# A head's values turned to tokens by VectorE in 32 by 32 blocks, in the recurrence of a streaming trunk

## What was changed

VectorE turns the values with 12 `transpose` instructions a head, each of 32 partitions by three 32 by 32 blocks, straight from `vfm` to `vtok`. TensorE's three transposes and ScalarE's copy are gone, with the semaphore between them. In the loop the new work stands in VectorE's list between `squares_rest` and the split of chunk 7, in the last trip after `far_operands`. TensorE waits for `v_tok` in `updates`.

```diff
--- before.py
+++ after.py
@@ -378,7 +378,7 @@
         t1 = yt[:, 2, :]
 
         names = ["scaled", "exps", "clamped", "logs", "sigmoids", "fgates", "queries", "gates", "logf", "decays", "ends_exp", "diffs",
-                 "diffs_exp", "odd_ready", "ke_ready", "pairs_ready", "v_turned", "v_tok", "k_turned", "k_tok", "levels_done",
+                 "diffs_exp", "odd_ready", "ke_ready", "pairs_ready", "v_tok", "k_turned", "k_tok", "levels_done",
                  "att_ready", "updates", "first_state", "second_state", "states", "zeroed", "o_raw", "o_squared", "o_sq_hi", "o_sq_lo", "o_summed", "o_logs", "o_rstd", "o_scaled",
                  "o_ready", "o_hi", "o_done", "s_loaded", "s_stored", "lb_ready"]
         S = {n: sem("h_" + n) for n in names}
@@ -428,7 +428,7 @@
         def values_out(act, r):
             act.wait_ge(chunk_done, last_chunk(IN, r, 2))
             if past_first(r):
-                act.wait_ge(S["v_turned"], r)
+                act.wait_ge(S["v_tok"], r)
             act.activation(vfm[:], psum[2][:, 0:T], ACT.Copy).then_inc(evacuated, 1)
 
         def gates_out(act, r):
@@ -470,10 +470,6 @@
             for n, out in enumerate((a["o_hp"], a["o_hs"])):
                 act.dma_start(out[bass.ds(t, 1), :, :].rearrange("h k v -> k (h v)"), s_new[:, n, :])\
                     .then_inc(S["s_stored"], 16)
-
-        def values_by_token(act, r):
-            act.wait_ge(S["v_turned"], r + 1)
-            act.activation(vtok[0:BL, :, :], TR[0:BL, 0:3 * P], ACT.Copy).then_inc(S["v_tok"], 1)
 
         def decay_exps(act, r):
             act.wait_ge(S["decays"], r + 1)
@@ -529,7 +525,6 @@
                 states_out(act, t)
                 state_load(act, t + 1)
             if main:
-                values_by_token(act, r)
                 decay_exps(act, r)
             hi(7)
             if main:
@@ -731,6 +725,8 @@
                 differences(dve, r)
             if tail:
                 squares_rest(dve, t)
+            if main:
+                values_by_token(dve, r)
             lo(7)
             if main:
                 decayed_queries(dve, r)
@@ -761,7 +757,7 @@
             decayed_keys(dve, r)
             near_operands(dve, r)
             far_operands(dve, r)
-            dve.wait_ge(S["o_raw"], t + 1)
+            values_by_token(dve, r)
             decayed_queries(dve, r)
             out_scaled(dve, t)
             silu_gate(dve, r)
@@ -776,15 +772,19 @@
             out_scaled(dve, r)
             out_rest(dve, r)
 
-        def turn_values(pe, r):
-            pe.wait_ge(S["scaled"], 4 * r + 3)
+        def values_by_token(dve, r):
+
+            dve.wait_ge(S["scaled"], 4 * r + 3)
             if past_first(r):
-                pe.wait_ge(S["k_tok"], r)
-            for n in range(NB):
-                tr = pe.transpose(TR[0:BL, n * P:(n + 1) * P], vfm[:, n * BL:(n + 1) * BL], ident[:])
-            tr.then_inc(S["v_turned"], 1)
+                dve.wait_ge(S["o_raw"], r)
+            for q in range(P // 32):
+                cols = vfm[32 * q:32 * q + 32, :].rearrange("p (b s m) -> p b s m", b=NB, m=32)
+                for i in range(SUBS):
+                    z = dve.transpose(vtok[32 * i:32 * i + 32, :, 32 * q:32 * q + 32], cols[:, :, i, :])
+            z.then_inc(S["v_tok"], 1)
 
         def updates(pe, t, su=SU):
+            pe.wait_ge(S["v_tok"], t + 1)
             for n in range(NB + 1):
                 up = pe.matmul(su[:, n * P:(n + 1) * P], ktok[0:BL, n, :], vtok[0:BL, min(n, NB - 1), :], start=True, stop=True)
             up.then_inc(S["updates"], 1)
@@ -812,7 +812,8 @@
 
         def turn_keys(pe, r):
             pe.wait_ge(S["ke_ready"], r + 1)
-            pe.wait_ge(S["v_tok"], r + 1)
+            if past_first(r):
+                pe.wait_ge(S["k_tok"], r)
             for n in range(NB):
                 tr = pe.transpose(TR[0:BL, n * P:(n + 1) * P], ke[:, n * BL:(n + 1) * BL], ident[:])
             tr.then_inc(S["k_turned"], 1)
@@ -843,8 +844,6 @@
                 pe.wait_ge(S["k_tok"], t + 1)
                 pe.wait_ge(S["att_ready"], t + 1)
                 updates(pe, t)
-            if main:
-                turn_values(pe, r)
             mm(3)
             if tail:
                 head_outputs(pe, t)
```

## The program it belongs to

```python
q, f, i, g = jnp.split(h @ w_in, 4, axis=-1)
v = heads(i, HG_DV)                                   # 256 + 32 tokens x 128 a head
o = o + jnp.einsum('bhitu,bhiuv->bhitv', a_diag, vs)  # scores times values
o = o.reshape(B, H, C, -1) + jnp.einsum('bhck,bhkv->bhcv', q * jnp.exp(b), S)
S_new = jnp.exp(b_last)[..., None] * S + jnp.einsum(
    'bhck,bhcv->bhkv', k * jnp.exp(b_last[:, :, None] - b), v)
```

## The kernel as it stood

| what | value |
|---|---|
| time, median of 3 | 2688.05 us (2688.02 to 2688.28) |
| the profiled execution's own time | 2687.86 us |
| its span | 2686.0 us |
| TensorE (PE) busy | 2656.1 us, 99% |
| VectorE (DVE) busy | 1764.7 us, 66% |
| ScalarE (ACT) busy | 1300.7 us, 48% |
| L784 PE, transposes of values | 48, median 271 ns, 45.3 to 506.9 us |
| L476 ACT, copy of values | 16, median 488 ns, 48.2 to 520.9 us |
| granted TensorE clock | 0.998 |

### Profiler output for the unedited kernel

One profiled execution on the slowest core, in us unless ns is written; L12 is line 12 of the kernel. 1 busy time (PEld: TensorE's weight loads), 2 busy tenths in 40 slices (PEclk: granted clock), 3 DMA queues, 4 the chain that ended last, 5 costly groups with the idle time before them and its releaser, 6 DMA issues.

```text
span 2686.0 us, 55267 instructions
## 1 busy us (share of the span) xinstructions
PE 2656.1 (99%) x19742; PEld 2634.8 (98%) x19742; DVE 1764.7 (66%) x2908; ACT 1300.7 (48%) x2173; POOL 407.1 (15%) x792
## 2 busy tenths in 40 slices
PE   9999999999999999999999999999999999999997
PEld 9999999999999999999999999999999999999997
DVE  7888888848776534676645855548767535767644
ACT  6565666545444433444444566545444333444443
POOL 2111111101322100222200000002222101222200
PEclk9999999999999999999999999999999999999999
DMA  6444444444545555545555422344554555444553
GB/s 237 144 139 138 142 139 131 140 166 133 178 159 167 161 164 166 168 161 167 160 169 164 145 89 87 118 162 140 168 167 161 163 164 168 164 166 162 161 170 114
DMA packets 122673, 413.60 MB, mean 154 GB/s; under 512 B 13856, under 2 KB 20160, under 8 KB 122592
## 3 DMA queue, kind: packets, MB, share of 16 engines
q1 hardware_dynamic: 114480, 406.37, 47.0%
q10 hardware_dynamic: 7056, 3.21, 0.4%
q0 software_dynamic: 1056, 2.92, 0.3%
HBM read 406.97 MB, written 5.48 MB: 154 GB/s over the span
## 4 chain that ended last, share of the span: by engine, by line
PE 95%; DVE 4%; ACT 0%; issue 0%; DMA 0%; DVEq 0%; SPq 0%; ACTq 0%
PE bank L248 30%; PE bank L250 30%; PE bank L249 29%; DVE X L1163 1%; DVE Y L1160 1%; DVE h_lo L1147 1%; DVE w_lo L242 1%; PE bank L1718 1%; PE bank L828 1%; PE bank L789 1%; DVE Y L1177 1%; PE bank L796 0%; PE bank L829 0%; PE bank L1723 0%; ACT w_hi L235 0%
## 5 line engine op out<-in xcount | busy, mean ns | idle before, releaser
L248 PE MATMUL bank<-h_hi,w_hi 128*128 128x288 f32 (+1 forms) x4208 | 1262.1, 300 | 11.3 <-DVE h_lo L1147 8.4
L242 DVE TENSOR_TENSOR w_lo<-raw,w_hi 128x1024 fp32r<-128x1024 f32 (+1 forms) x784 | 952.3, 1225 | 451.8 <-ACT w_hi L235 451.4
L249 PE MATMUL bank<-h_lo,w_hi 128*128 128x288 f32 (+1 forms) x4208 | 1248.3, 297 | 0.0
L250 PE MATMUL bank<-h_hi,w_lo 128*128 128x288 f32 (+1 forms) x4208 | 1244.7, 296 | 0.0
L235 ACT ACTIVATE w_hi<-raw 128x1024 fp32r<-128x1024 f32 (+1 forms) x784 | 805.9, 1037 | 848.9 <-PE bank L250 843.0
L248 PEld LDWEIGHTS bank<-h_hi,w_hi 128*128 128x128 f32 x4208 | 788.8, 187 | 18.1 <-DVE h_lo L1147 11.4
L250 PEld LDWEIGHTS bank<-h_hi,w_lo 128*128 128x128 f32 x4208 | 792.3, 188 | 0.2
L249 PEld LDWEIGHTS bank<-h_lo,w_hi 128*128 128x128 f32 x4208 | 790.3, 188 | 0.6
L1332 POOL TENSOR_TENSOR ext<-yt,small 128x256 f32<-128x256 f32 x176 | 213.4, 1213 | 1500.8 <-ACT yt L1218 1034.7
L248 PE MATMUL bank<-g_hi,w_hi 128*128 128x288 f32 x1408 | 416.8, 296 | 0.0
L249 PE MATMUL bank<-g_lo,w_hi 128*128 128x288 f32 x1408 | 415.4, 295 | 0.0
(11 more groups left out here) (261 smaller groups left out, 2089.1 us busy)
## 6 DMA issues: line engine op xcount, KB each, us to landing
raw<-in_w_fi SPq DMA_DIRECT2D x352, 512.0 KB, 4.0
raw<-in_w_hi_in SPq DMA_DIRECT2D x128, 512.0 KB, 4.0
raw<-in_w_fo SPq DMA_DIRECT2D x128, 512.0 KB, 3.5
raw<-in_w_fo SPq DMA_DIRECT2D x64, 384.0 KB, 3.3
raw<-in_w_ho SPq DMA_DIRECT2D x32, 512.0 KB, 4.1
raw<-in_w_mo SPq DMA_DIRECT2D x32, 512.0 KB, 3.9
raw<-in_w_down SPq DMA_DIRECT2D x18, 512.0 KB, 4.1
raw<-in_w_ukv SPq DMA_DIRECT2D x16, 512.0 KB, 3.7
```

Of the source, the lines that this page charges most:

```text
L242: dve.tensor_tensor(lo, raw[:, ch.slot, 0:ch.units * P], hi.bitcast(F32), ALU.subtract).then_inc(lo_done, 1)
L248: pe.matmul(out, top[:, w], rhs_hi, start=start, stop=False)
L249: pe.matmul(out, top[:, w], rhs_lo, start=False, stop=False)
L250: return pe.matmul(out, rest[:, w], rhs_hi, start=False, stop=stop)
```

## Timing with the edit

New time over old: 1.0105, so slower.

| | before | after |
|---|---|---|
| time, median | 2688.05 us (5 runs) | 2716.38 us (5 runs, 2715.68 to 2717.12) |
| ratio | | 1.0105, 95% interval 1.0094 to 1.0117 |
| span of the profiled execution | 2686.0 us | 2715.3 us |
| PE, DVE, ACT busy | 2656.1, 1764.7, 1300.7 us | 2664.8, 1814.6, 1295.7 us |
| granted TensorE clock | 0.998 | 0.992 |

What follows compares the result with a forecast made beforehand. The prediction took the loop as bound by one ring through TensorE, ScalarE and VectorE, nearly without slack. 14 full heads x 0.3 to 0.7 us plus 1 to 2 us drain: 2688 + 9 = 2697 us, range 2683 to 2711.

Steps and rivals of the forecast that it cites:

- the two ends: Recurrence's start and drain: 1 to 2 us in the drain, where transposes stand before the last splits; no start term.
- no slack in the ring: Recurrence's loop through TensorE, ScalarE and VectorE: nearly no slack, TensorE's own work only about 0.2 us shorter.
- TensorE's saved 0.34 us a head: Three fp32 transposes removed from TensorE, some 5.4 us over 16 heads, become a longer wait for the new states.
- the rival: Loop has slack or a transpose costs under 0.12 us; TensorE's 5.4 us come free: 2682.5 us; chance of faster 0.13.
- the cost of one transpose: VectorE, after L709: 0.17 to 0.20 us each with 96 elements a partition, 2.0 to 2.4 us a head.
- this case: VectorE's transposes in the loop: if each costs 0.3 us, the time is near 2715 us.
- its own sum: Whole kernel: 14 full heads x 0.3 to 0.7 us, plus 1 to 2 us in the drain: 2688 + 9 = 2697 us.

## Looking back

### Why the direction was right and the size was wrong

**The main cause.** Before the change the recurrence's loop is one ring: TensorE's output products, then ScalarE's squares, exponentials and weight split, then VectorE's splits, scores, gates and states, then TensorE's output products of the next head. VectorE had 1.74 us free in it, between the end of `squares_rest` and the last weight split, where it waited for ScalarE. Twelve transposes take 3.40 us there. The excess of 1.66 us is the growth of the period, the time from one head's states to the next head's: from 31.38 to 33.02 us. Over the recurrence that is 22.5 us, and the two ends, where VectorE had no gap, add 6.8 us: 29.3 us between the profiled executions, 28.3 us between the medians. With 6 of the 12 transposes (1.69 us) the period was 31.36 us and the time 2689.8 us; with 6 of the 12 moved to another place, where VectorE also waited, 31.85 us and 2698.1 us. After the change TensorE no longer belongs to the ring: VectorE waits only for ScalarE's answers to its own work of shortly before (2.08, 0.59 and 0.37 us a trip), and TensorE waits for VectorE.

**Right: the kernel has no slack in the ring.** The prediction took this from eight waits of 0.2 us of TensorE for a head's new states, in an engine that is 99% busy. The step held. In the kernel after such a wait is 2.1 us where TensorE's clock had not fallen in the trip before: 1.64 us of longer period, 0.34 us of saved work, 0.17 us of before. Behind a trip with a lower clock it is 0.55 to 0.67 us or none.

**Right: TensorE's saved 0.34 us a head turns into waiting.** With TensorE's three transposes put back, and the bank that they fill not read, the kernel took 2715.75 us against 2716.38 us, which is within the spread of either, and the wait fell from 2.1 to 1.8 us.

**Right: the rival's price.** The prediction's other side was that a transpose costs under 0.12 us, or the ring has slack, with 2682.5 us. With only one transpose of twelve left the time was 2683.1 us. So the relief is worth 5.0 us to a kernel that need not pay for it on VectorE. The price of 0.12 us is right too: with the copy gone from ScalarE VectorE had 1.42 us of room, a twelfth of which is 0.12 us. But the rival gave the whole gain to TensorE. TensorE's wait of 0.2 us was the same as before in that kernel, so its list and the rest of the ring had shortened by about as much, the one by the three transposes, the other by ScalarE's copy (0.39 us from start to start). No run took off one without the other.

**Wrong: the cost of one transpose.** This is the step that failed. The prediction estimated 0.17 to 0.20 us for an instruction of 96 elements a partition, from three short subtractions that took 0.147 us each. Rows of the kernel before give what such an instruction is made of, the first two for subtractions, the last two for copies of 32 partitions out of PSUM:

```profile
206.91 0.45 DVE L659 TENSOR_TENSOR Y<-Y 128x288 f32<-128x288 f32 x1
207.28 0.35 DVE L661 TENSOR_TENSOR Y<-Y 128x192 f32<-128x192 f32 x1
...
223.30 0.24 DVE L584 COPY lev<-bank 32x96 f32<-32x96 f32 x1
223.47 0.20 DVE L585 COPY lev<-bank 32x64 f32<-32x64 f32 x1
```

288 elements took 0.37 us to the next start and 192 took 0.27 us (the next started at 207.55), so 1.04 ns an element and about 0.07 us fixed. The copy of 32x96, the transposes' own shape, took 0.17 us, the same fixed part. So the estimate was right for such instructions, and wrong for a transpose, which costs 0.283 us from start to start. Twelve transposes of one block in place of three cost 0.216 us each. Their slope is 1.05 ns an element, that of the subtractions, so the fixed part is 0.18 us, some 0.11 us more. Twelve times 0.11 is 1.3 us a head, which is the difference between an excess of 0.3 and one of 1.6 us. The Trainium skill, in "Vector Engine (DVE) Microarchitecture Reference", section 3.8, "The reshape front-end and per-opcode configuration", says that the transposing array sustains one element per cycle per lane; the slope of 1.05 ns agrees with the 1.04 ns that the same page of the Trainium skill gives for a cycle in section 5.2. That section, "Measured stream behaviour on trn2", gives about 75 ns an instruction for built-in operations with one or two sources, behind each other; the subtractions agree with that and the transposes, with 0.18 us, do not.

The prediction did price this case: it said that at 0.3 us a transpose the time would be near 2715 us, which is close to the 2716.4 us measured at 0.283 us. Part of that closeness is luck: at 0.283 us its own sum gives 2688 + 14 x 1.66 + 1 to 2 = 2712 to 2713 us, and the rest came from the two ends, below. The prediction set the case beyond its range, whose upper end of 2711 us rested on an instruction that no row of the profile held.

**Wrong: the two ends.** The prediction counted 14 full heads and 1 to 2 us for the drain. The first head and the last have no gap to fill. In the trip of the first head VectorE's split followed the subtractions with no wait before the change, and now comes 3.4 us later; the first states are 3.62 us late. In the drain, the last trips, the transposes stand whole in VectorE's list between the scores' operands and the last splits, where VectorE had waited for hardly anything, and the last stretch grew by 3.15 us. So the two ends cost 6.8 us, and the steady part, with the trips next to it (0.80, 20.30 and 1.39 us), 22.5 us.

**A small one, not foreseen.** One steady period is 33.69 us in place of 33.02 us. The windows of the kernel after show TensorE's granted clock there (columns: length, busy time with counts by engine, clock, DMA share, GB/s):

```profile
201.00:212.00 11.00, 10.14 (x78) 9.91 (x76) 8.28 (x20) 5.84 (x9) 0.00 (x0) 1.00 0.48 156
212.00:217.00 5.00, 3.96 (x19) 3.96 (x20) 4.96 (x16) 0.86 (x2) 0.00 (x0) 0.64 0.54 161
217.00:223.00 6.00, 6.00 (x36) 6.00 (x36) 5.82 (x20) 4.56 (x10) 0.00 (x0) 0.73 0.22 73
223.00:229.00 6.00, 6.00 (x47) 6.00 (x46) 4.48 (x18) 3.01 (x7) 1.57 (x2) 1.00 0.27 87
```

TensorE waited for the states until 213.04, and over the next stretches the mean granted clock is 0.64 and 0.73, a mixture of the full level of 2.4 GHz and the half level of 1.2 GHz. Its square sums came late, and VectorE waited for the root behind them:

```profile
225.46 0.52 DVE L688 SCALAR_TENSOR_TENSOR yt<-row_tiles,gnorm_w,small 128x288 f32<-128x288 f32 x1 [0.54 <-ACT small L496]
```

That trip is 0.67 us longer than the others. The first head's trip, also with a mean clock of 0.90, took 33.52 us; in the kernel with TensorE's transposes put back, whose clock stayed at 1.00 there, it took 32.97 us. Together these two trips come to an estimated 1.2 us, which may be why the profiled execution lies 0.7 us above the median. Elsewhere in the steady trips a mean clock of 0.95 changed no period by more than 0.06 us: TensorE worked off its loss inside its wait. The clock fell in trips that began with a long wait, but not in all of them: in 6 of the 8 with a wait of 1.7 to 2.4 us, and in 4 of 10 with 1.8 us when the transposes were put back. With one block a transpose (14 waits of 1.3 to 1.7 us) and with the transposes in two places (14 of 0.9 to 1.2 us) it was 1.00 in every trip. That the wait brought the clock down is not shown beyond this.

### What to carry to other kernels

An engine that is 99% busy may still be paced by another: look for short waits that come back in every trip, and follow what the awaited engine does all the way round, before pricing work taken off the busy one. When work moves to an engine with a gap, compare the work with that one gap, in each place of the schedule where the work stands, the first and the last trip too, which may have none. And price an instruction that the profile doesn't hold with a range wide enough for another fixed cost, above all when it is issued a dozen times a head: here 0.11 us an instruction decided most of the size, and the two ends the rest.

### What the runs showed of the hardware that was not expected

- VectorE's fp32 transpose of 32 partitions costs 0.216 us with one 32 by 32 block and 0.283 us with three, back to back. That is 0.18 us fixed and 1.05 ns an element; 12 of them take 3.40 us, where TensorE needed 0.34 us and ScalarE 0.49 us (0.39 us from start to start) for the same 288 by 128 values. A copy of the same 32 by 96 shape out of PSUM took 0.17 us. Why the fixed part of a transpose is so large stays open.
- After TensorE had waited some 2 us for the states, its mean granted clock was 0.64 over 212 to 217 us and 0.73 over the next 6 us, though it was busy without a pause from 213.04 us on. Over a whole trip the mean was 0.90 or 0.95 in 6 of the 8 trips that began with a wait of 1.7 to 2.4 us, and 1.00 in all 28 that began with one of 0.9 to 1.7 us in two other kernels. Before the change, with waits of 0.2 us, every trip from the first head's states on ran at 1.00.
